# The second layer's layer norm takes the order of work of the first: shifted by the mean of four tiles, sums among the last blocks

**Profiler page.** How to read it: one execution, slowest core, us unless ns; L and a number is a source line. 1 busy time by engine, 2 the same in 40 slices (tenths; PEclk the granted TensorE clock), 3 DMA queues, 4 the chain that set the end, 5 groups by cost and what they waited for, 6 DMA issues and landing times.

```text
span 1901.2 us, 35880 instructions
## 1 busy us (share of the span) xinstructions
PE 1768.2 (93%) x14794; PEld 1396.7 (73%) x14794; DVE 1098.8 (58%) x1446; ACT 815.1 (43%) x1213; POOL 702.2 (37%) x488
## 2 busy tenths in 40 slices
PE   7999999977998999999976997999998999999996
PEld 6777877766775877777766773766676888888875
DVE  6675787643465118887643454668945446546454
ACT  4333645533534443645533524356735324323332
POOL 2564533210252435633210241442443535343332
PEclk9998999999999999999999998999998999999998
DMA  9772223200431522233200532321243322222232
GB/s 367 250 254 67 89 95 98 76 26 4 178 100 44 173 78 78 88 95 100 74 26 4 178 100 78 148 74 56 67 144 127 95 67 80 65 83 72 67 100 100
DMA packets 63202, 193.25 MB, mean 102 GB/s; under 512 B 5936, under 2 KB 6192, under 8 KB 62672
## 3 DMA queue, kind: packets, MB, share of 16 engines
q1 hardware_dynamic: 63056, 191.10, 30.4%
HBM read 173.25 MB, written 17.83 MB: 101 GB/s over the span
## 4 chain that ended last, share of the span: by engine, by line
PE 65%; issue 15%; DVE 12%; POOL 4%; ACT 4%; POOLq 0%; DVEq 0%; ACTq 0%
PE proj L2392 40%; PE aux L2411 7%; PE aux L2659 4%; POOL w_lo_sb L708 4%; DVE area_sb L1417 3%; DVE slots_sb L1420 2%; DVE slots_sb L1417 2%; PE aux L2572 1%; PE proj L2659 1%; PE aux L2433 1%; PE aux L3143 1%; PE aux L3149 1%; PE aux L2422 1%; DVE slots_sb L2082 1%; PE aux L3140 1%
## 5 line engine op out<-in xcount | busy, mean ns | idle before, releaser
L708 POOL TENSOR_TENSOR w_lo_sb<-w_raw_sb,w_hi_sb 128x512 fp32r<-128x512 f32 x462 | 684.7, 1503 | 1024.3 <-ACT w_hi_sb L795 1024.1
L2392 PE MATMUL proj<-act_hi_sb,w_hi_sb 128*128 128x512 f32 x1480 | 604.0, 408 | 14.7 <-POOL w_lo_sb L708 4.2
L2392 PE MATMUL proj<-act_hi_sb,w_lo_sb 128*128 128x512 f32 x1480 | 578.7, 391 | 0.0
L2392 PE MATMUL proj<-act_lo_sb,w_hi_sb 128*128 128x512 f32 x1480 | 577.5, 390 | 0.0
L795 ACT ACTIVATE w_hi_sb<-w_raw_sb 128x1024 fp32r<-128x1024 f32 x231 | 244.3, 1058 | 675.7 <-PE proj L2392 496.2
L2392 PEld LDWEIGHTS proj<-act_hi_sb,w_hi_sb 128*128 128x128 f32 x1480 | 278.6, 188 | 99.0 <-issue 30.6
L2392 PEld LDWEIGHTS proj<-act_lo_sb,w_hi_sb 128*128 128x128 f32 x1480 | 279.1, 189 | 62.8 <-issue 8.9
L2392 PEld LDWEIGHTS proj<-act_hi_sb,w_lo_sb 128*128 128x128 f32 x1480 | 278.5, 188 | 60.2
L2411 PE MATMUL aux<-act_hi_sb,w_hi_sb 128*128 128x512 f32 x336 | 138.0, 411 | 22.3 <-issue 18.2
L1417 DVE TENSOR_TENSOR area_sb<-area_sb 128x256 f32<-128x256 f32 (+1 forms) x180 | 117.5, 696 | 44.3 <-PE aux L2573 28.1
L2659 PE MATMUL aux<-area_sb 64*64 64x64 f32 x4096 | 111.3, 223 | 32.5 <-issue 19.8
(11 more groups left out here) (307 smaller groups left out, 2319.0 us busy)
## 6 DMA issues: line engine op xcount, KB each, us to landing
w_raw_sb<-wall SPq DMA_DIRECT2D x231, 512.0 KB, 3.6
area_sb<-w_ada SPq DMA_DIRECT2D x32, 512.0 KB, 5.4
slots_sb<-w_ada SPq DMA_DIRECT2D x32, 256.0 KB, 7.3
gate_scr<-stage_sb SPq DMA_DIRECT2D x32, 256.0 KB, 2.2
area_sb<-gate_scr SPq DMA_DIRECT2D x8, 1024.0 KB, 9.1
x_scr<-area_sb SPq DMA_DIRECT2D x3, 2048.0 KB, 7.7
area_sb<-x_scr SPq DMA_DIRECT2D x2, 2048.0 KB, 13.5
area_sb<-lru_gates SPq DMA_DIRECT2D x1, 3584.0 KB, 11.6
```

What stands on the lines that cost most here:

```text
L708: nc.gpsimd.tensor_tensor(w_lo[:, b % 2, :, :].rearrange("p k n -> p (k n)")[:, half], w_raw[:, b % 2, half], w_hi[:, b % 2, :, :].rearran ...
L2392: ins = MM(bank, w[:, s, k, :], a[:, t, :], start=(start and i == 0), stop=(stop and i == len(terms) - 1))
```

**Old kernel.**

| what | value |
|---|---|
| time, median of 3 runs | 1904.98 us (1899.09 to 1905.9) |
| the profiled execution's own time | 1902.98 us |
| its span in the profile | 1901.2 us |
| PE (TensorE matmul) busy | 1768.2 us, 93% |
| DVE (VectorE) busy | 1098.8 us, 58% |
| ACT (ScalarE) busy | 815.1 us, 43% |
| POOL (GpSimd) busy | 702.2 us, 37% |

**Reference program.**

```python
merged = jax.nn.sigmoid(g_hg) * y_hg + jax.nn.sigmoid(g_rw) * y_rw
out = merged @ w_out[l]
x = layer_norm(DN_ALPHA * x + (1.0 + gate_raw[:, None]) * out, ln_g[l], ln_b[l])   # end of layer l
...
h = rms_norm(x, norm_pre[layer])        # second block
u = h @ w_in                            # LRU input
```

**Modification.** The second layer's end now runs the same code as the first's, on all three engines. On TensorE the sum over tiles 0 to 3 is followed by squares and a second sum between the blocks 5, 6 and the halves of 7. On ScalarE the second layer also rounds one more weight block (`weights(b_out + 9)`) between the last squares and the square of the delta. On VectorE all tiles are shifted by the mean of the first four, and later centred by the delta: tiles 0 to 4 ahead of the inverse deviation, tiles 5 to 7 inside the scaling loop.

```diff
-        if l == 0:
-            jobs.add(("ln_delta", l), 4)
+        jobs.add(("ln_delta", l), 4)
...
-                else:
-                    for m in range(3, KT + 2):
-                        weights(b_out + m)
-                    for m in range(KT):
-                        if m < 7:
                             act.wait_ge(S("xc_ready"), 7 * l + m + 1)
-                            evacuated_job(act, ("ln_mean", l))
                         square(("ln", l), m, xa[:, m, :])
-                    inverse_root(merged[:, 0, :], ("ln_var", l), 1.0 / D, 1e-5, S("ln_rs"))
+                ln_squares(0, 1)
+                weights(b_out + 7)
+                ln_squares(2, 3, 4, 5)
+                weights(b_out + 8)
+                ln_squares(6, 7)
+                if l:
+                    weights(b_out + 9)
+                A(merged[:, 1, :], job_ready(act, ("ln_delta", l)), ACT.Square, scale=1.0 / D).then_inc(S("ln_dsq"), 1)
+                evacuated_job(act, ("ln_var", l))
+                chain.done(A(merged[:, 0, :], merged[:, 0, :], ACT.Ln, bias=1e-5))
+                A(merged[:, 0, :], merged[:, 0, :], ACT.Exp, scale=-0.5).then_inc(S("ln_rs"), 1)
...
+                job_ready(dve, ("ln_delta", l))
+                for m in range(5):
+                    ln_centred(m)
+                dve.wait_ge(S("ln_rs"), l + 1)
...
                     for m in range(KT + 1):
                         if m < KT:
-                            tt(xa[:, m, :], xa[:, m, :], merged[:, 0, :], ALU.mult).then_inc(S("ln_scaled"), 1)
+                            ln_scaled(m)
                         if m:
                             dve.wait_ge(S("ln_scaled"), KT * l + m)
                             TS(xa[:, m - 1, :], xa[:, m - 1, :], V(f"ln_g{l}", m - 1), V(f"ln_b{l}", m - 1),
...
-                    for m in range(4, KT):
-                        used(project(b_out + m, tiles=outs))
-                        for k in (range(4) if m == 4 else (m - 1,)):
-                            add_up(k)
-                    job_full(add_up(7), ("ln_mean", l))
-                    sum_squares(("ln", l), ("ln_var", l))
+                used(project(b_out + 4, tiles=outs))
+                mean_of_first()
+                used(project(b_out + 5, tiles=outs))
+                add_sq(0, 1, 2, 3)
+                used(project(b_out + 6, tiles=outs))
+                add_rest(4)
+                add_rest(5)
+                add_sq(4, 5)
+                project(b_out + 7, tiles=outs[0:4], rows=range(0, 4), stop=False)
+                add_rest(6)
+                add_sq(6)
+                used(project(b_out + 7, tiles=outs[4:], rows=range(4, 8), start=False, open_bank=False))
+                add_rest(7)
+                add_sq(7)
```

More of the change, by code:

```diff
@@ L1156, in _ @@
                 high_merged(7)
-                if l == 0:
-                    for m in range(3, 7):
-                        weights(b_out + m)
[L1161 to L1164, removed]
-                            else:
[L1166 to L1178, removed]
-                    for m in range(3, KT + 2):
-                        weights(b_out + m)
-                    for m in range(KT):
-                        if m < 7:
@@ L1183, in _, with ln_squares @@
+                for m in range(3, 7):
+                    weights(b_out + m)
+                def ln_squares(*which):
+                    for m in which:
+                        if m < 5:
                             act.wait_ge(S("xc_ready"), 7 * l + m + 1)
                         else:
-                            evacuated_job(act, ("ln_mean", l))
+                            evacuated(act, b_out + m)
                         square(("ln", l), m, xa[:, m, :])
-                    inverse_root(merged[:, 0, :], ("ln_var", l), 1.0 / D, 1e-5, S("ln_rs"))
+                ln_squares(0, 1)
@@ new lines, in _ @@
+                for m in range(5):
+                    out_added(m)
+                x = job_ready(dve, ("ln_mean", l))
+                for m in range(KT):
+                    if m < 4:
+                        evacuated_job(dve, ("out", l, m))
+                    elif m == 4:
+                        evacuated(dve, b_out + m)
+                    ins = stt(xa[:, m, :], x, -1.0 / HALF, xa[:, m, :], ALU.mult, ALU.add)
+                    job_read(ins, ("ln_mean", l)) if m == 7 else ins.then_inc(S("xc_ready"), 1)
@@ new lines, in _, with ln_centred @@
+                for m in range(5, KT):
+                    if m < 7:
+                        dve.wait_ge(S("xc_ready"), 7 * l + m + 1)
+                    else:
+                        evacuated_job(dve, ("ln_mean", l))
+                    out_added(m)
+                x = job_ready(dve, ("ln_var", l))
+                dve.wait_ge(S("ln_dsq"), l + 1)
+                job_read(stt(merged[:, 0, :], x, 1.0 / D, merged[:, 1, :], ALU.mult, ALU.subtract), ("ln_var", l))
+                def ln_centred(m):
+                    if m > 4:
+                        evacuated(dve, b_out + m)
+                    x = aux[jobs(("ln_delta", l))[0]][:, :]
+                    ins = stt(xa[:, m, :], x, -1.0 / D, xa[:, m, :], ALU.mult, ALU.add)
+                    job_read(ins, ("ln_delta", l)) if m == 7 else ins.then_inc(S("ln_centred"), 1)
@@ new lines, in _, with ln_scaled @@
+                job_ready(dve, ("ln_delta", l))
+                for m in range(5):
+                    ln_centred(m)
+                dve.wait_ge(S("ln_rs"), l + 1)
+                def ln_scaled(m):
+                    if m > 4:
+                        ln_centred(m)
+                    if m < 7:
+                        dve.wait_ge(S("ln_centred"), 7 * l + m + 1)
+                    else:
+                        evacuated_job(dve, ("ln_delta", l))
+                    tt(xa[:, m, :], xa[:, m, :], merged[:, 0, :], ALU.mult).then_inc(S("ln_scaled"), 1)
@@ L1989, in _, with next_h @@
+                def next_h(m):
+                    if m > 1:
+                        dve.wait_ge(split_lo, SPLITS["h", 1] + m - 1)
+                    dve.wait_ge(S("ln_scaled"), m + 1)
+                    TS(ST[m % 2], xa[:, m, :], DV["h_scale"][:, m:m + 1], DV["h_shift"][:, m:m + 1], ALU.mult, ALU.add)\
+                        .then_inc(split_src, 1)
+                if l == 0:
                     for m in range(KT + 2):
@@ L2965, in _ @@
                 outs = (4, 5, 6, 7, 0, 1, 2, 3)
[L2967 to L3003, removed]
-                    x = job_open(pe, ("ln_mean", l))
-                    def add_up(m):
-                        if m < 4:
-                            evacuated_job(pe, ("out", l, m))
-                        else:
-                            evacuated(pe, b_out + m)
-                        return MM(x, C("ones"), xa[:, m, :], start=(m == 0), stop=(m == 7))
-                    for m in range(4, KT):
-                        used(project(b_out + m, tiles=outs))
-                        for k in (range(4) if m == 4 else (m - 1,)):
-                            add_up(k)
-                    job_full(add_up(7), ("ln_mean", l))
-                    sum_squares(("ln", l), ("ln_var", l))
@@ new lines, in mean_of_first, with add_rest @@
+                def mean_of_first():
+                    x = job_open(pe, ("ln_mean", l))
+                    for m in range(4):
+                        evacuated_job(pe, ("out", l, m))
+                        ins = MM(x, C("ones"), xa[:, m, :], start=(m == 0), stop=(m == 3))
+                    job_full(ins, ("ln_mean", l))
+                def add_rest(m):
+                    x = aux[jobs(("ln_delta", l))[0]][:, :] if m > 4 else job_open(pe, ("ln_delta", l))
+                    if m == 4:
+                        pe.wait_ge(S("xc_ready"), 7 * l + 5)
+                    else:
+                        evacuated(pe, b_out + m)
+                    ins = MM(x, C("ones"), xa[:, m, :], start=(m == 4), stop=(m == 7))
+                    if m == 7:
+                        job_full(ins, ("ln_delta", l))
@@ new lines, in add_sq @@
+                def add_sq(*which):
+                    for m in which:
+                        add_square(("ln", l), ("ln_var", l), m)
+                used(project(b_out + 4, tiles=outs))
[7 more added lines that the diff above has]
+                project(b_out + 7, tiles=outs[0:4], rows=range(0, 4), stop=False)
```

**After the run.** The kernel needs nearly the same time, 0.28% more.

The changed kernel takes 1910.99 us (median of 17 runs, 1906.91 to 1919.97), the kernel before 1905.95 us beside it (17 runs, 1899.09 to 1912.26). The ratio is 1.0028, with a 95% interval of 1.0017 to 1.0039: about 5 us slower. The profiled execution has a span of 1908.4 us, against 1901.2 us before.

What follows compares the result with a forecast made beforehand. TensorE (93% busy) was taken to bound the kernel, with only about 50 us at the second layer's end open to change; the terms summed to between 0.5 us faster and slower: 1904.5 us, 8 in 10 between 1898.5 and 1909.

Steps and rivals of the forecast that it cites:

- The price up to the inverse deviation: Second layer's end, first sum to first scaling: 0.1 us gained, against 0.4 us of delay counted.
- the new order: Sums at the second layer's end: saved waits for centring and first square, less added work, gain 0.1 us.
- the weight activation: ScalarE, between last square and square of the delta: takes 1.06 us, partly inside a wait, counted as 0.4 us delay.
- The centrings inside the loop: VectorE behind the inverse deviation: three more centrings of 0.68 us, say 2.1 us.
- a slack of 2.9 us: ScalarE squared VectorE's last tile late, held by TensorE; the 2.1 + 0.3 us of delay was to fit there.
- The first layer: It already runs the new order, so it priced the second: 35.47 us against 35.59 us, first sum to first scaling.
- The slower side that I named: Before the next normalisation's squares: longer TensorE idling lowers its clock, slowing LRU blocks; 5 to 10 us, 1912 us, chance 0.04.

**Why the prediction was wrong.**

The main cause of the outcome is a PSUM bank (PSUM is the memory in which TensorE collects its sums). The next RMS norm's sum of squares uses the bank in which the change puts the delta sum, and VectorE reads the delta for the last time in the middle of the scaling loop, until 1176.66 us. TensorE starts the squares at 1176.72 us, 6.75 us later than before, counted from the layer norm's first sum, and ends them 6.64 us later. With the sum of squares alone moved to another bank the changed kernel took 1902.65 us, 0.9987 of the kernel before (interval 0.9968 to 1.0006); with a late start of these sums alone put into the kernel before it took 1910.45 us, 1.0028 of it (1.0013 to 1.0044), as the change does (1.0017 to 1.0039).

- I forecast no change, 1904.5 us, with 1909 us as the upper end. The kernel takes 1910.99 us.
- The price up to the inverse deviation was about right. I estimated that the way from the first sum to the first scaled tile would gain 0.1 us by the new order and lose 0.4 us by the weight activation, 0.3 us in all. Before it took 35.59 us, and after 1167.57 - 1131.82 = 35.75 us, 0.16 us more; the two parts were not measured apart.
- The centrings inside the loop were priced rightly. With them I expected 2.4 us of delay for VectorE's last tile. It came 1175.63 - 1131.49 = 44.14 us after the first sum before, and 1178.31 - 1131.82 = 46.49 us after it now, 2.35 us later.
- The step that failed is the next one: that this delay fits into a slack of 2.9 us, in which ScalarE had waited for TensorE. The slack is there: in the kernel with the other bank VectorE's last tile comes at 46.49 us too, and the sums end 48.73 us after the first sum, as before (48.82). But the step took it for granted that TensorE would start the squares when the first is made, as before. In its place the wait for the bank, a term that my sum did not have, put the start off: it came 44.90 us after the first sum, against 38.15 us before and 38.31 us with the other bank. I read when the tiles are ready, and not who reads the destination of the sums last. The line that moves `ln_delta` into bank 4, right ahead of the sum `rms_pre0` in the same bank, stood in the diff.
- The first layer was a good model of the duration up to the scaling (35.47 us there, 35.75 us here), but no model of what follows it: there the next step is a projection, and no sum of squares wants bank 4 at that point.
- The slower side that I named was half right, and its time near the measured one by luck. I named a longer idle time of TensorE ahead of these sums, which would lower its clock and keep the LRU blocks at the lower level for longer, with 5 to 10 us, 1912 us and 0.04 of chance; no row stood behind the 5 to 10 us. The idle time came (13.12 us against 5.26), but it is the late start that costs, and not the clock. In the first 2 us of the sums the granted clock is 0.50, the lower of its two levels (1.2 GHz), before and after, and the eight sums take 10.56 us after and 10.67 us before, from first start to last end. The LRU's projection starts at 0.50 in both as well: ten of its matmuls run slowly after, nine before, and one more is about 0.2 us (0.43 us from start to start at the lower level, 0.23 us at the upper). Nor does that number follow the idle time: it is twelve with the sum in another bank, after 6.53 us of idleness. The Trainium skill's page "TensorE: Matmul & The Clock Gate", section "Part 1: The HAM clock gate (the "warmup" mystery)", says that the clock is gated by how busy the engine has been and knows two levels only. This trace agrees, with 0.50 after TensorE's idle stretch and 1.00 in the projection's later blocks (1200 to 1210 us).

The last slow matmul of the LRU's projection, before and after:

```profile
1188.88 0.53 PE L2411 MATMUL aux<-act_hi_sb,w_lo_sb 128*128 128x512 f32 x1
```

```profile
1196.28 0.53 PE L2390 MATMUL aux<-act_hi_sb,w_hi_sb 128*128 128x512 f32 x1
```

The busy time of each engine in each stretch and the granted clock (PEclk), first of the kernel before:

```profile
core 0: us, PE busy (x) PEld busy (x) DVE busy (x) ACT busy (x) POOL busy (x), PEclk, DMA share, GB/s
1160.00:1170.00 10.00, 4.74 (x11) 1.58 (x10) 3.00 (x7) 6.82 (x10) 0.00 (x0) 0.93 0.00 2
1170.00:1180.00 10.00, 9.80 (x16) 3.30 (x15) 5.63 (x11) 5.18 (x8) 0.00 (x0) 0.73 0.35 127
1180.00:1190.00 10.00, 4.98 (x14) 3.75 (x14) 6.73 (x10) 5.46 (x8) 0.00 (x0) 0.66 0.24 84
```

And of the kernel after:

```profile
core 0: us, PE busy (x) PEld busy (x) DVE busy (x) ACT busy (x) POOL busy (x), PEclk, DMA share, GB/s
1160.00:1170.00 10.00, 2.69 (x8) 0.92 (x6) 6.86 (x12) 6.52 (x8) 2.50 (x2) 0.79 0.18 53
1170.00:1180.00 10.00, 3.28 (x4) 1.47 (x5) 8.20 (x15) 1.26 (x2) 0.00 (x0) 0.50 0.07 28
1180.00:1190.00 10.00, 7.28 (x13) 2.23 (x11) 0.00 (x0) 6.94 (x9) 0.00 (x0) 0.84 0.51 182
```

The rows show the shape of the loss. Before, TensorE was busy for 9.80 us of the stretch from 1170 to 1180 us and VectorE for 5.63 us of it. After, VectorE is busy for 8.20 us and TensorE for 3.28 us, all from 1176.72 us on; in the next stretch TensorE works with ScalarE, and VectorE is idle. What had overlapped now runs for the most part one after the other.

The timed loss, 1.0028 (3 to 7 us by its interval), and the 6.64 us by which the sums end later in the one profiled execution agree within the interval. The late end is passed on: the gap from the sums' end to the first LRU matmul is 5.02 us in both.

**What to carry to other kernels.**

When a change adds an accumulation or moves a reader of one, list for its PSUM bank the jobs behind it and who reads it last; a read that is cheap where it stands can hold back a later sum that has nothing to do with it (here by 44.90 - 38.31 = 6.59 us, as the other bank alone took them off). An order of work that is priced well at one place of a kernel has to be priced again at another by what follows it there. When a trace shows TensorE idle and names a VectorE line whose output TensorE doesn't read, look at what that line reads.

**What was not expected of the hardware.**

A longer idle time of TensorE ahead of its eight sums did not make them slower. From first start to last end, waits for squares included, they took 10.67 us after 5.26 us of idleness (the kernel before) and 10.56 us after 13.12 us (the changed kernel). After 6.53 us (the sum in another bank) they took 10.42 us, and there the last squares waited for VectorE's tiles. After 8.11 us (all centrings ahead of the scaling) they took 9.50 us, and after 11.32 us (the kernel before with the late start) 9.77 us. The times do not grow with the idleness: at this place the longer one had no price of its own by the clock.
